# Channel mixer on 8 cores: conv state columns of the sample copied into PSUM by ScalarE instead of by identity products

## The diff under test

The two identity products in the third unit of each second-half pass go. ScalarE copies the four state columns of each side into the bank itself, after TensorE's products of that side have ended and before its own first tap, and waits for its copy to end. The fp32 identity and its load (one DMA on the queue of SyncE) go as well.

```diff
--- before.py
+++ after.py
@@ -186,7 +186,6 @@
     accg = [cb.take([128, 480], F32) for _ in range(NSET)]
     accl = [cb.take([128, 480], F32) for _ in range(NSET)]
     gT = cb.take([128, 24, GCOLS], BF16)
-    ident = cb.take([128, 128], F32)
 
     gp2 = bc[:, 0:D]
     t2 = [bc[:, 1024 + 1024 * i:2048 + 1024 * i] for i in range(2)]
@@ -214,8 +213,8 @@
         return sem(name)
 
 
-    m_cst, m_bc, m_gpre, m_gv, m_id, m_idb, m_ws, m_wri, m_vns, m_osm, m_gp2, m_h2, m_h2l, m_y = [S("m_" + n) for n in (
-        "cst", "bc", "gpre", "gv", "id", "idb", "ws", "wri", "vns", "osm", "gp2", "h2", "h2l", "y")]
+    m_cst, m_bc, m_gpre, m_gv, m_idb, m_ws, m_wri, m_vns, m_osm, m_gp2, m_h2, m_h2l, m_y = [S("m_" + n) for n in (
+        "cst", "bc", "gpre", "gv", "idb", "ws", "wri", "vns", "osm", "gp2", "h2", "h2l", "y")]
     m_x = [S("m_x%d" % n) for n in range(NXI)]
     m_ac = [S("m_ac%d" % n) for n in range(NXO)]
     m_xs = [S("m_xs%d" % n) for n in range(NXO)]
@@ -242,8 +241,8 @@
     a_lg, a_rg, v_ys, p_wo, a_sm, a_lm, a_rm, v_mn = [S(n) for n in (
         "a_lg", "a_rg", "v_ys", "p_wo", "a_sm", "a_lm", "a_rm", "v_mn")]
 
-    v_halo, p_up, a_t0, v_ft, v_fs, a_ge, l_g, l_gs = [S(n) for n in (
-        "v_halo", "p_up", "a_t0", "v_ft", "v_fs", "a_ge", "l_g", "l_gs")]
+    v_halo, p_up, a_st, a_t0, v_ft, v_fs, a_ge, l_g, l_gs = [S(n) for n in (
+        "v_halo", "p_up", "a_st", "a_t0", "v_ft", "v_fs", "a_ge", "l_g", "l_gs")]
 
     p_dn, a_sf, a_lf, a_rf, v_t2 = [S(n) for n in ("p_dn", "a_sf", "a_lf", "a_rf", "v_t2")]
 
@@ -368,11 +367,6 @@
         sp.wait_ge(v_mn, 17)
         sp.dma_start(out=gp2[:, :], in_=bc_d[:, BC_GP2:BC_GP2 + D]).then_inc(m_gp2, 16)
 
-        sp.wait_ge(p_wo, 17)
-        sp.wait_ge(p_ss, 10)
-        sp.wait_ge(p_tr, 34)
-        sp.wait_ge(v_ys, 40)
-        sp.dma_start(out=ident[:, :], in_=ident_d[:, :]).then_inc(m_id, 16)
         sp.wait_ge(p_up, 144)
         sp.wait_ge(v_halo, 1)
         sp.wait_ge(m_h2, 16 * 9)
@@ -975,7 +969,6 @@
             pe.wait_ge(v_mn, 17)
         if u == 72:
             pe.wait_ge(m_h2l, 16)
-            pe.wait_ge(m_id, 16)
         if u == 74:
 
             pe.wait_ge(v_t2, 8)
@@ -983,12 +976,6 @@
             pe.wait_ge(v_ft, 4 * LAST[u] + 4)
             if withS and j > 0:
                 pe.wait_ge(v_fs, 2 * j)
-        if withS:
-            o = _off["ffnst"]
-            for bk, cc in ((bg, j), (bl, 24 + j)):
-                pe.matmul(bk[:, n + 2:n + 134].rearrange("p (a b) -> p a b", a=2)[:, :, 0:2], lhsT=ident[:, :],
-                          rhs=cst[:, o + cc * 4:o + cc * 4 + 4].rearrange("p (a b) -> p a b", a=2), start=True,
-                          stop=True)
         for bk, hb in ((bg, 0), (bl, 1)):
             for kt in range(8):
                 m = pe.matmul(bk[:, 0:n + 2], lhsT=wup[j % 3][:, kt, hb * 128:(hb + 1) * 128],
@@ -1426,6 +1413,13 @@
         for i, cc in ((0, j), (1, 24 + j)):
             acc = (accg, accl)[i][u % NSET]
             act.wait_ge(p_up, 2 * u + i + 1)
+            if h == 1 and p == 2:
+
+                o = _off["ffnst"] + cc * 4
+                n = PIECES[p][1]
+                act.activation(out=B[BANK[u] + i][:, n + 2:n + 134].rearrange("p (a b) -> p a b", a=2)[:, :, 0:2],
+                               in_=cst[:, o:o + 4].rearrange("p (a b) -> p a b", a=2), func=AF.Copy).then_inc(a_st, 1)
+                act.wait_ge(a_st, 2 * j + i + 1)
             if u >= NSET:
                 act.wait_ge(l_g, u - NSET + 1)
             if h == 1 and p == 2 and j > 0:
```

## The computation

```python
def causal_dwconv(x, prev, w, b):
    k = w.shape[0]
    t = x.shape[1]
    xp = jnp.concatenate([prev.astype(x.dtype), x], axis=1)
    y = b
    for j in range(k):
        y = y + xp[:, j:j + t] * w[j]
    return y.astype(x.dtype), xp[:, xp.shape[1] - (k - 1):]

# in layer(), with D_FF = 3072 and a conv of width 3:
hn2 = rmsnorm(x, g_pre2)
up = hn2 @ w_up
upc, new_ffn = causal_dwconv(up, ffn_prev, w_conv_f, b_conv_f)
f = (jax.nn.gelu(upc[..., :D_FF]) * upc[..., D_FF:]) @ w_down
x = x + rmsnorm(f, g_post2)
```

## Baseline

| what | value |
|---|---|
| time, median of 3 runs | 896.46 us (894.41 to 896.99) |
| span of the profiled execution, slowest core (core 1) | 899.0 us |
| spans of all cores | 890.6 to 899.0 us |
| TensorE busy | 791.6 us, 88% |
| VectorE busy | 576.0 us, 64% |
| ScalarE busy | 516.7 us, 57% |
| 700 to 740 us: TensorE, VectorE, ScalarE, GpSimd busy | 40.00, 32.20, 25.41, 17.55 us |
| 640 to 680 us: the same | 40.00, 33.13, 25.19, 18.31 us |
| granted TensorE clock in both stretches | 1.00 of full |

### Profiler output for the unedited kernel

One profiled execution on the slowest core, in us unless ns is written; L12 is line 12 of the kernel. 1 busy time (PEld: TensorE's weight loads), 2 busy tenths in 40 slices (PEclk: granted clock), 3 DMA queues, 4 the chain that ended last, 5 costly groups with the idle time before them and its releaser, 6 DMA issues.

```text
span 899.0 us, 15909 instructions; the slowest of 8 cores (890.6 to 899.0 us)
## 1 busy us (share of the span) xinstructions
PE 791.6 (88%) x4918; PEld 455.0 (51%) x4918; DVE 576.0 (64%) x1011; ACT 516.7 (57%) x948; POOL 231.8 (26%) x308
## 2 busy tenths in 40 slices
PE   0588689579669779789999999999999999999995
PEld 0354234234334345556666644457777777754442
DVE  2569768868877877878888811138778877841111
ACT  1559748747947978957776611146666666641111
POOL 3310011001002013345555410014444444420100
PEclk9999799789999999999999999999999999999998
DMA  9990127325206727776777483333343344203333
GB/s 181 198 218 27 24 83 188 76 42 139 73 4 120 138 46 157 147 142 122 136 127 130 80 199 51 58 57 51 69 71 56 64 71 69 51 9 47 50 58 57
DMA packets 33331, 82.84 MB, mean 92 GB/s; under 512 B 13856, under 2 KB 14304, under 8 KB 32352
## 3 DMA queue, kind: packets, MB, share of 16 engines
q0 software_dynamic: 16656, 55.91, 38.8%
q1 hardware_dynamic: 16592, 25.91, 9.2%
HBM read 99.27 MB, written 20.62 MB: 133 GB/s over the span
## 4 chain that ended last, share of the span: by engine, by line
PE 76%; ACT 6%; DVE 6%; issue 5%; DMA 5%; POOL 0%; DVEq 0%; ACTq 0%; SPq 0%; POOLq 0%
PE ps L994 34%; PE ps L1028 20%; PE ps L647 7%; PE ps L727 7%; PE ps L998 2%; DMA sb_r<-w_in 2%; PE ps L658 2%; DMA sb_xio<-x 2%; DVE sb_arena L1683 1%; PE ps L638 1%; DVE sb_arena L1511 1%; PE ps L989 1%; PE ps L714 1%; DMA h<-sb_hn2T 1%; ACT sb_arena L1099 1%
## 5 line engine op out<-in xcount | busy, mean ns | idle before, releaser
L994 PE MATMUL ps<-sb_hn2T,sb_xio 128*128 128x343 bf16 (+1 forms) x2304 | 352.7, 310 | 7.6 <-DVE sb_arena L1977 4.5
L1977 DVE SCALAR_TENSOR_TENSOR sb_arena<-ps,sb_cst,sb_arena 128x341 f32<-128x341 f32 (+2 forms) x576 | 305.5, 590 | 60.8 <-ACT sb_arena L1433 60.4
L994 PEld LDWEIGHTS ps<-sb_hn2T,sb_xio 128*128 128x128 bf16 x2304 | 221.9, 98 | 117.0 <-issue 9.7
L1433 ACT ACTIVATE sb_arena<-ps,sb_cst 128x341 f32<-128x341 f32 (+2 forms) x288 | 187.3, 655 | 114.3 <-PE ps L998 44.3
L505 POOL TENSOR_TENSOR sb_arena<-sb_arena 128x342 bf16<-128x342 f32 x144 | 131.2, 914 | 205.7 <-ACT sb_arena L1414 152.3
L1028 PE MATMUL ps<-sb_r,sb_arena 128*128 128x512 bf16 x816 | 176.4, 379 | 0.0
L1028 PEld LDWEIGHTS ps<-sb_r,sb_arena 128*128 128x128 bf16 x816 | 79.8, 98 | 95.9
L2003 DVE SCALAR_TENSOR_TENSOR sb_bc<-ps,sb_smf,sb_bc 128x1024 f32<-128x1024 f32 x17 | 21.8, 1283 | 155.4 <-ACT sb_smf L1460 155.4
L647 PE MATMUL ps<-sb_arena,sb_r 128*128 128x512 bf16 (+1 forms) x480 | 101.0, 368 | 6.1 <-ACT sb_arena L1089 1.8
L1455 ACT ACTIVATE sb_xio<-ps 128x1024 bf16<-128x1024 f32 x17 | 17.4, 1024 | 142.5 <-PE ps L1028 142.5
L1414 ACT ACTIVATE sb_arena<-sb_arena 128x342 f32<-128x342 f32 x144 | 71.8, 498 | 4.9 <-DVE sb_arena L1977 4.8
(11 more groups left out here) (125 smaller groups left out, 663.6 us busy)
## 6 DMA issues: line engine op xcount, KB each, us to landing
sb_xio<-w_up POOLq DMA_DIRECT2D x48, 512.0 KB, 5.5
sb_xio<-x SPq DMA_DIRECT2D x17, 512.0 KB, 7.4
sb_xio<-x POOLq DMA_DIRECT2D x17, 512.0 KB, 6.1
y<-sb_xio SPq DMA_DIRECT2D x17, 512.0 KB, 4.4
y<-sb_bc POOLq DMA_DIRECT2D x17, 512.0 KB, 5.4
sb_r<-w_down POOLq DMA_DIRECT2D x12, 512.0 KB, 7.3
sb_r<-w_in POOLq DMA_DIRECT2D x4, 1024.0 KB, 17.0
h<-sb_hn2T SPq DMA_DIRECT2D x9, 256.0 KB, 4.2
```

The costliest lines, as they stand in the source:

```text
L994: m = pe.matmul(bk[:, 0:n + 2], lhsT=wup[j % 3][:, kt, hb * 128:(hb + 1) * 128], rhs=hn2T[:, kt, t0:t0 + n + 2], start=(kt == 0), stop=(kt ...
L1433: act.activation(out=acc[:, 0:nq], in_=B[BANK[u] + i][:, 0:nq], func=AF.Identity, scale=C("wcf", 1, cc * 3), bias=C("bcf", 1, cc)).then_in ...
L1977: dve.scalar_tensor_tensor(out=acc[:, 0:nq], in0=bk[:, tap:tap + nq], scalar=C("wcf", 1, cc * 3 + tap), in1=acc[:, 0:nq], op0=ALU.mult, op ...
```

## Measured

The edit saved 1.1% of the run time.

| | kernel before | changed kernel |
|---|---|---|
| median time | 896.46 us (894.41 to 898.78, 5 runs) | 887.02 us (885.61 to 888.21, 5 runs) |
| ratio | | 0.9894, 95% interval 0.9878 to 0.9909 |
| span of the profiled execution, slowest core | 899.0 us | 887.2 us |
| spans of all cores | 890.6 to 899.0 us | 882.6 to 887.2 us |
| second half's up-projection, median of 8 cores | 199.15 us | 190.51 us |

The kernel is faster by 1.06%, 9.4 us; the interval allows 8.2 to 10.9 us. In some executions the cores of one die show a lower granted clock and take longer; the times and ratios given here leave those out. The second half's up-projection is measured on each core from the start of its first product to the start of the first down-projection product. It is shorter by 8.64 us, which is 24 x 0.36 us. The eight cores agree on each of the two lengths within 0.23 us.

The account below looks back on a forecast made before the run. The prediction took TensorE's never-resting stream in the second half to bound the kernel: 896.5 - 8.6 (identity products) - 0.3 (drain) + 0.1 (end of stage) = 887.7 us, range 885.0 to 890.8.

Parts of the forecast that it names:

- TensorE's stream is the limit: Second half: TensorE is busy 40.00 of 40 us, so what leaves its stream comes off the time unless another engine limits.
- 0.36 us per pass from the distance of starts: Identity products start at 701.32, the next bf16 product at 701.68; removing them saves 24 x 0.36 = 8.6 us.
- 8.31 us per pass: Length of each second-half pass before the change, from 191.1 / 23, between 601.7 and 792.8 us.
- Another 0.3 us gained from drain around the products: TensorE's stream around the removed products: merged rows hide some of the drain, a further gain of 0.3 us.
- 0.1 us lost at the end of the stage: Last gelu product comes 0.4 us later; at most 0.2 us is lost, and 0.1 us enters the sum.
- 0.6 us in hand: TensorE's margin at the end of the stage, about 0.6 us, against a last gelu product 0.4 us later.
- The copies run in slack: ScalarE's two copies per pass, 0.3 to 0.4 us each, delay VectorE about 0.4 us, within 1.36 us of slack.
- A table load for Copy, the way to a slower kernel: ScalarE: four 1.28 us loads per pass would make a pass 11.0 us, the time about 961 us; given little chance.

## Looking back

### Why the prediction was right, and which terms were off

**The main cause.** In the 24 passes of the second half's up-projection TensorE never rests, and the two small fp32 identity products took 0.36 us of each pass. Taking them out shortened that stretch from 199.15 to 190.51 us, 8.64 us, on the cores' median. Issuing them twice in the kernel before lengthened it by 10.7 us, and making them in bf16 at the same place shortened it by 7.47 us, so it is their fp32 form that costs. The whole kernel gained 9.4 us (8.2 to 10.9), so the stretch accounts for it within the interval.

**TensorE's stream is the limit: held.** It was busy for 40.00 of 40 us before and after, at a granted clock of 1.00. What left the stream came off the time, and the down-projection products behind that stretch took the same 93.4 us.

**0.36 us per pass from the distance of starts: held to the hundredth.** The identity products began at 701.32 us and the next bf16 product at 701.68; the pass went from 8.30 to 7.94 us. The records' own durations, 0.50 us for the group, would have said 12 us. (The forecast's 8.31 us per pass ran to the start of the last product's record; counted from group to group it is 8.30, and nothing hangs on it.)

**Another 0.3 us gained from drain around the products, and 0.1 us lost at the end of the stage: both were off.** The drain had no row behind it. The stretch shrank by 24 x 0.36 = 8.64 us and no more, so the term is zero. The loss at the end was to come from the last gelu product, for which the 24th product of the down-projection waits; that one is due 23 x 0.216 = 4.97 us behind the first. GpSimd's rows of the product in the kernel before and in the changed one:

```profile
799.67 0.91 POOL L505 TENSOR_TENSOR sb_arena<-sb_arena 128x341 bf16<-128x341 f32 x1 [0.84 <-ACT sb_arena L1414]
787.67 0.90 POOL L499 TENSOR_TENSOR sb_arena<-sb_arena 128x341 bf16<-128x341 f32 x1 [0.84 <-ACT sb_arena L1401]
```

The down-projection began at 796.22 us before and at 783.96 us after. The gelu product was ready 800.58 - 796.22 = 4.36 us behind that before, and 788.57 - 783.96 = 4.61 us after. So 0.36 us of the forecast's 0.6 us in hand were left, and nothing was lost: the 432 products took 93.41 and 93.40 us. The time forecast, 887.7 us, was 0.7 us over the measured 887.02; the mechanism alone gives 896.46 - 8.64 = 887.82 us, so that the two wrong terms brought the forecast 0.1 us nearer is luck. The remaining 0.8 us is inside what the times of one kernel scatter by, and no cause is shown for it. It is not a wait for the dropped identity load, which had landed over 190 us before TensorE asks for it; with the load put back the stretch stayed at 190.50 us.

**The copies run in slack: held, with a smaller price than forecast.** VectorE's work on that unit was forecast to come 0.4 us later, and 0.9 us to stay of the 1.36 us of slack between VectorE's last read of the PSUM bank and TensorE's next product into it. It came 0.27 us later and 1.10 us stayed, since the copy began 0.11 us earlier, counted from TensorE's next stream, than the tap that it delays had. Leaving the copies out altogether, and with them the state of the sample, gave 190.50 us for the stretch against 190.51. Making each copy four times delayed that work by another 0.99 us and brought the stretch to 193.11 us, 0.11 us per pass; VectorE then left the bank at 702.45 us, 0.11 us before TensorE's waiting weight load started. The slack is real, but it ends before the 1.10 us are used up, as TensorE wants the bank for its weight load, 0.15 us ahead of the product.

**A table load for Copy, the way to a slower kernel: did not happen.** ScalarE's lines in the changed kernel from 600 to 780 us (busy us, mean ns | idle before) have one table load in all, and it belongs to the gelu (L1427 is the first tap, L1401 the gelu, L1420 the copy):

```profile
L1427 ACT ACTIVATE sb_arena<-ps,sb_cst 128x473 f32<-128x473 f32 (+1 forms) x137 | 92.1, 672 | 30.5 <-POOL sb_arena L499 11.6 <-PE ps L981 8.8 <-ACT ps L1420 8.7
L1401 ACT ACTIVATE sb_arena<-sb_arena 128x342 f32<-128x342 f32 (+2 forms) x69 | 35.5, 514 | 0.0
L1420 ACT ACTIVATE ps<-sb_cst 128x4 f32<-128x4 f32 x46 | 8.1, 176 | 23.4 <-PE ps L985 23.4
L1401 ACT ACT_TABLE_LOAD x1 | 1.3, 1283 | 0.0
```

The Trainium skill, page "ScalarE: Activation LUTs", section "Table sets: the hidden batching unit", says that copy and identity are part of every set. The trace agrees: 46 copies of 176 ns in this stretch, between Identity and gelu, without a load of their own.

### What to carry to other kernels

Where TensorE's stream is full, a product is priced by how far it pushes the start of the next one. A fp32 product of four columns took 0.18 us there, about seven times the 0.025 us of the same product in bf16, and 0.22 us where it followed other fp32 products, so look for stray fp32 products in a bf16 stream first: rounding the operand, where the result allows it, gets most of what removing it gets (7.5 of 8.6 us here). Work moved to a neighbouring engine is free as long as the bank's slack covers its delay; measure that slack from the last read of the bank to the start of the next stream into it, 1.36 us here, take off the lead of its weight load and the time from the read to that load (0.15 and 0.11 us here), and check what is left afterwards.

### What the runs showed of the hardware that was not expected

- The product of four columns costs TensorE very different amounts by its type: two fp32 products took 0.36 us of the stream behind bf16 products, two more right behind them 0.45 us, and two in bf16 0.05 us. The fp32 weight load took 190 ns in the records and came twice per product, the bf16 load 96 ns and once. In a row of fp32 products the loads, and the products with them, started 0.11 us apart. The Trainium skill, page "TensorE: Matmul & The Clock Gate", section "Weight-path perf modes — Fast Weight Load (FWL) and DoubleRow", has the fast load on for 128 weights of any type but fp32; the two load times agree with it. Its section "Back-to-back issue gap" gives a floor of about 25 ns for small products; the measured 0.049 / 2 us agrees with that for bf16.
- A ScalarE copy of 128 x 4 values into PSUM took 177 ns; with each one waited for, four in a row took 0.97 us, while from a copy to the tap that waited for it went 0.38 us. The price of a small operation in a chain can't be multiplied from the gap at its end.
